# Cross-attention on one core: where scores, turned probabilities and projection units stand in TensorE's order

## The edit

In TensorE's order the scores of head 2 go between the turn of head 0 and its weighted values, and the scores of head 3 directly behind these. The turn of head 1 then comes ahead of the first projection unit. From there on each head's two units of the output projection (`out_of(h, 0)` and `out_of(h, 1)`) stand around the weighted values of the next head, and the turn of head h + 2 follows the second. ScalarE's and VectorE's orders are rewritten to go with it: exponentials and maxima of heads 2 and 3 come earlier, and the weight splits are spread between the copies. No instruction is added or removed.

```diff
--- before.py
+++ after.py
@@ -719,17 +719,34 @@
                 splits_to(begin + 2)
                 exponent(1)
                 queries(1)
-                for h in range(HEADS):
-                    n = HEADS * l + h
-                    act.wait_ge(pt_done, n + 1)
+                def turned_probs(h):
+                    act.wait_ge(pt_done, HEADS * l + h + 1)
                     nc.scalar.activation(probs_t[:, h % 2, :, :], ps[:, 6, :].rearrange("p (m t) -> p m t", t=T),
                                          ACT.Copy).then_inc(pt_ready, 1)
-                    act.wait_ge(pv_done, n + 1)
+
+                def hi_of_head(h):
+                    act.wait_ge(pv_done, HEADS * l + h + 1)
                     nc.scalar.activation(xs[:, 2 * h:2 * h + 2, :], ps[:, 7, :].rearrange("p (b t) -> p b t", t=T),
                                          ACT.Copy).then_inc(at_hi, 1)
-                    if h + 2 < HEADS:
-                        exponent(h + 2)
-                    splits_to(gemms[("o", l, 0)]["first"] + 2 * h + 1)
+
+                begin = gemms[("o", l, 0)]["first"]
+                turned_probs(0)
+                splits_to(begin + 1)
+                exponent(2)
+                hi_of_head(0)
+                turned_probs(1)
+                exponent(3)
+                splits_to(begin + 2)
+                hi_of_head(1)
+                splits_to(begin + 3)
+                turned_probs(2)
+                splits_to(begin + 4)
+                hi_of_head(2)
+                splits_to(begin + 5)
+                turned_probs(3)
+                splits_to(begin + 6)
+                hi_of_head(3)
+                splits_to(begin + 7)
                 splits_to(gemms[("o", l, 1)]["end"])
                 if l == 0:
                     splits_to(gemms[("v", 1, 0)]["end"] - 1)
@@ -1233,15 +1250,26 @@
                 divide(0)
                 maximum(1)
                 splits_to(gemms[("q", l, 1)]["end"])
-                for h in range(HEADS):
-                    if h + 1 < HEADS:
-                        divide(h + 1)
+                def lo_of_head(h):
                     dve.wait_ge(at_hi, HEADS * l + h + 1)
                     tt(xs[:, 8 + 2 * h:10 + 2 * h, :], ps[:, 7, :].rearrange("p (b t) -> p b t", t=T),
                        xs[:, 2 * h:2 * h + 2, :].bitcast(F32), ALU.subtract).then_inc(at_ready, 1)
-                    if h + 2 < HEADS:
-                        maximum(h + 2)
-                    splits_to(gemms[("o", l, 0)]["first"] + 2 * h + 1)
+
+                begin = gemms[("o", l, 0)]["first"]
+                divide(1)
+                splits_to(begin + 1)
+                maximum(2)
+                lo_of_head(0)
+                maximum(3)
+                divide(2)
+                divide(3)
+                splits_to(begin + 2)
+                lo_of_head(1)
+                splits_to(begin + 4)
+                lo_of_head(2)
+                splits_to(begin + 6)
+                lo_of_head(3)
+                splits_to(begin + 7)
 
                 rest = layer_norm(3 * l + 1, [paired_source(("o", l, c), 2 * l * c) for c in range(2)], x_tok,
                                   [lambda c=c: evacuated(dve, ("o", l, c)) for c in range(2)])
@@ -1824,16 +1852,18 @@
 
                 by_feature(("q", l, 1), *x_hl, hook=lambda n: scores(n - gemms[("q", l, 1)]["first"])
                            if n - gemms[("q", l, 1)]["first"] < 2 else None)
-                for h in range(HEADS):
-                    turn_probs(h)
-                    if h == 1:
-                        out_of(h - 1, 1)
-                    weighted(h)
-                    if h > 1:
-                        out_of(h - 1, 1)
+                turn_probs(0)
+                scores(2)
+                weighted(0)
+                scores(3)
+                turn_probs(1)
+                for h in range(HEADS - 1):
+                    out_of(h, 0)
+                    weighted(h + 1)
+                    out_of(h, 1)
                     if h + 2 < HEADS:
-                        scores(h + 2)
-                    out_of(h, 0)
+                        turn_probs(h + 2)
+                out_of(HEADS - 1, 0)
                 out_of(HEADS - 1, 1)
                 if l == 0:
                     by_token(("v", 1, 0), *mem_hl, hook=turn_inside(1, ("v", 1, 0)))
```

## What the kernel has to compute

```python
def cross_attention(x, mem, wq, wk, wv, wo):
    bsz, seq, _ = x.shape
    q = (x @ wq).reshape(bsz, seq, N_XHEADS, XHEAD_DIM)
    k = (mem @ wk).reshape(bsz, -1, N_XHEADS, XHEAD_DIM)
    v = (mem @ wv).reshape(bsz, -1, N_XHEADS, XHEAD_DIM)
    scores = jnp.einsum('bshd,bmhd->bhsm', q, k) * (XHEAD_DIM ** -0.5)
    probs = jax.nn.softmax(scores.astype(jnp.float32), axis=-1).astype(v.dtype)
    out = jnp.einsum('bhsm,bmhd->bshd', probs, v).reshape(bsz, seq, D_MODEL)
    return out @ wo

for l in range(DEPTH):          # DEPTH 2, D_MODEL 1024, SEQ 256
    y = hybrid_mixer(x, ...)
    x = layer_norm(ALPHA * x + y, ln_mix_g[l], ln_mix_b[l])
    y = cross_attention(x, mem, xa_wq[l], xa_wk[l], xa_wv[l], xa_wo[l])
    x = layer_norm(ALPHA * x + y, ln_xa_g[l], ln_xa_b[l])
    y = swiglu_ffn(...) if l % 2 == 0 else moe_ffn(...)
    x = layer_norm(ALPHA * x + y, ln_ffn_g[l], ln_ffn_b[l])
```

## Where the time went without the edit

| what | value |
| --- | --- |
| median of 3 runs | 1765.95 us (1758.63 to 1768.19) |
| profiled execution | 1760.54 us, span 1758.7 us |
| TensorE busy (PE) | 1695.3 us, 96% of the span |
| VectorE busy (DVE) | 1471.3 us, 84% |
| ScalarE busy (ACT) | 1093.0 us, 62% |
| share of the chain that ended last | PE 83%, DVE 8%, ACT 1%, DMA 1% |
| layer 0, 249 to 291 us | PE busy 38.96 of 42.00 us |
| layer 1, 695 to 738 us | PE busy 35.53 of 43.00 us |

### One profiled run, no edit

The page is one execution under the profiler, slowest core; times in us unless marked ns, Lnnn a source line. Parts: engine busy times, 40 slices in busy tenths (PEclk is TensorE's granted clock), DMA queues, the critical chain, the costliest instruction groups (busy, mean ns, idle before and its releaser), DMA issues.

```text
span 1758.7 us, 24645 instructions
## 1 busy us (share of the span) xinstructions
PE 1695.3 (96%) x9660; PEld 1450.4 (82%) x9660; DVE 1471.3 (84%) x1680; ACT 1093.0 (62%) x1153; POOL 161.3 (9%) x192
## 2 busy tenths in 40 slices
PE   7977999999999999899999999999999999999996
PEld 7967897999999889678888888888888888888785
DVE  7998857695579785669989999898899899898898
ACT  5423344434343544357787787877777777877774
POOL 1000001991004000000000000000000000000100
PEclk9999999999999999889999999999999999999999
DMA  9534454656654554369999999999999999999995
GB/s 329 161 113 144 151 180 151 226 180 195 188 156 139 174 192 171 105 209 375 370 379 369 362 373 375 369 361 378 378 355 377 376 370 356 380 378 361 398 359 220
DMA packets 171356, 491.72 MB, mean 280 GB/s; under 512 B 15089, under 2 KB 17153, under 8 KB 171105
## 3 DMA queue, kind: packets, MB, share of 16 engines
q1 hardware_dynamic: 165200, 468.25, 73.9%
q0 software_dynamic: 5616, 19.73, 3.1%
q10 hardware_dynamic: 416, 2.10, 0.3%
HBM read 484.25 MB, written 5.77 MB: 279 GB/s over the span
## 4 chain that ended last, share of the span: by engine, by line
PE 83%; DVE 8%; ACT 1%; issue 1%; DMA 1%; DVEq 0%; ACTq 0%
PE ps L1951 35%; PE ps L1956 17%; PE ps L1582 5%; PE ps L1583 5%; PE ps L1587 5%; PE ps L1600 3%; PE ps L1601 3%; PE ps L1605 3%; DVE w_lo L843 2%; PE ps L1941 1%; PE ps L1813 1%; PE ps L1791 1%; DVE wave L1001 1%; DVE tiny L1066 1%; DMA raw<-in_moe_w 1%
## 5 line engine op out<-in xcount | busy, mean ns | idle before, releaser
L843 DVE TENSOR_TENSOR w_lo<-raw,w_hi 128x1024 fp32r<-128x1024 f32 x889 | 1086.1, 1250 | 216.7 <-ACT w_hi L579 126.0
L781 ACT ACTIVATE w_hi<-raw 128x1024 fp32r<-128x1024 f32 x672 | 701.1, 1060 | 149.2 <-PE ps L1956 137.9
L1951 PE MATMUL ps<-w_hi,xe 128*128 128x512 f32 x1792 | 495.0, 398 | 0.2 <-ACT w_hi L781 0.2
L1951 PEld LDWEIGHTS ps<-w_hi,xe 128*128 128x128 f32 x1792 | 334.4, 188 | 78.7 <-ACT w_hi L781 0.7
L579 ACT ACTIVATE w_hi<-raw 128x1024 fp32r<-128x1024 f32 x217 | 228.7, 1059 | 267.8 <-PE ps L1587 157.0
L1956 PE MATMUL ps<-w_lo,xe 128*128 128x512 f32 x896 | 282.6, 396 | 0.3 <-DVE w_lo L843 0.2
L1582 PE MATMUL ps<-xs,w_hi 128*128 128x256 f32 x1024 | 255.8, 287 | 13.0 <-ACT w_hi L579 8.8
L1583 PE MATMUL ps<-xs,w_hi 128*128 128x256 f32 x1024 | 252.9, 284 | 0.0
L1951 PE MATMUL ps<-w_hi,het 128*128 128x512 f32 x896 | 248.7, 399 | 0.0
L1582 PEld LDWEIGHTS ps<-xs,w_hi 128*128 128x128 f32 x1024 | 197.9, 193 | 15.7 <-DVE xs L860 7.3
L1956 PEld LDWEIGHTS ps<-w_lo,xe 128*128 128x128 f32 x896 | 168.1, 188 | 42.8 <-DVE w_lo L843 2.5
(11 more groups left out here) (388 smaller groups left out, 1571.5 us busy)
## 6 DMA issues: line engine op xcount, KB each, us to landing
raw<-in_moe_w SPq DMA_DIRECT2D x675, 512.0 KB, 5.5
raw<-in_ffn_w SPq DMA_DIRECT2D x66, 512.0 KB, 4.2
raw<-in_w_in SPq DMA_DIRECT2D x48, 512.0 KB, 4.1
raw<-in_xa_wv SPq DMA_DIRECT2D x16, 512.0 KB, 3.8
raw<-in_xa_wk SPq DMA_DIRECT2D x16, 512.0 KB, 3.7
raw<-in_w_out SPq DMA_DIRECT2D x16, 512.0 KB, 3.8
raw<-in_xa_wq SPq DMA_DIRECT2D x16, 512.0 KB, 4.4
raw<-in_xa_wo SPq DMA_DIRECT2D x16, 512.0 KB, 5.0
```

The source lines that it names most:

```text
L781: nc.scalar.activation(w_hi[:, m % SPLIT, :], raw[:, m % RAW, :], ACT.Copy).then_inc(hi_ready, 1)
L843: tt(w_lo[:, n % SPLIT, :], raw[:, n % RAW, :], w_hi[:, n % SPLIT, :].bitcast(F32), ALU.subtract).then_inc(lo_ready, 1)
L1951: mm(ps[:, banks + h_, :], x(k0 + i), wh[:, i, 512 * h_:512 * h_ + 512], start=(first_ and i == 0 and x is x_hi), stop=False, skip_group_c ...
```

## Forecast, written ahead of the run

TensorE was taken to bound the stretch and what follows; 1.88 us of waits and two pauses of about 0.2 us vanish, about 2.3 us a layer: 1765.95 - 4.6 = 1761.4 us. Predicted 1761 us, range 1754 to 1768.

## Timing with the edit

The edit hardly moved the run time (-0.17%).

The changed kernel takes 1758.82 us (median of 20 runs, 1754.97 to 1761.58) against 1761.12 us for the kernel before (20 runs, 1758.63 to 1768.19). The ratio, worked out from all runs and not from the two medians, is 0.9983, 95% interval 0.9975 to 0.9990, which is 3.0 us less (1.8 to 4.4). The first three runs of the kernel before, whose median was 1765.95 us, lay high in its own spread.

What follows compares the result with a forecast made beforehand.

Steps and rivals of the forecast that it cites:

- a saving of about 4.6 us: Both attention layers: waits for ScalarE's copy of turned probabilities shrink, about 2.3 us saved a layer, 4.6 us for both.
- The point of 1761 us: Whole kernel: 1765.95 us less the 4.6 us saved in the attentions gives 1761.4 us, or 0.26%.
- "No gain" in head 0: Head 0's weighted values in each layer: idle goes from 1.16 to about 1.2 us despite head 2's scores as filler.
- 0.7 us of idle ahead of head 2's scores: Head 0's gap: these scores need the second half of the queries, copied by 696.62 us; turns are issued by about 695.9.
- the longer chain through exponentials and values: First projection unit: a weight split and head 2's exponentials precede the copy of head 0's values; about 0.5 us idle.
- What follows is bound by TensorE as well, so it reaches the end: Behind the attentions: TensorE bounds the rest, so the whole 4.6 us arrives in the kernel's time.
- The strongest way to a slower kernel: Attention, both layers: copies land behind weight splits, TensorE waits 2.8 us in two heads; about 1776 us. Slower over 0.5%: 0.04.

## Looking back

### Why the prediction was right, and where its steps were off

The prediction said 1761 us, no change by more than 0.5%, and a saving of about 4.6 us. Measured are 1758.82 us and a ratio of 0.9983 (0.9975 to 0.9990), 3.0 us less. Range and direction hold. The range, 1754 to 1768 us, holds the time of the kernel before as well, so the time alone does not confirm the mechanism; the traces do. The point of 1761 us says little of the saving, since it was counted from 1765.95 us, the median of three runs, and 20 runs gave 1761.12. And that a saving of 4.6 us comes as near to 3.0 as it does is in part luck: two terms were off, in opposite ways, 0.9 us too little in the attentions and 2.5 us of them that did not arrive.

**The cause of the saving.** TensorE no longer waits for ScalarE's copy of the turned probabilities ahead of a head's weighted values. Before, it waited 3.04 us a layer in three heads (1.16, 1.19 and 0.69 us). After, work stands in the gap and no such wait is left; the stretch from head 0's turn to the last projection group fell from 37.11 to 34.36 us in layer 1 and from 37.08 to 34.36 us in layer 0. With the turns of heads 2 and 3 put back directly ahead of their weighted values, and all else new, each of the two waits came back with 0.69 us, the stretch grew from 34.36 to 36.20 us, and the kernel took 1763.26 us, a ratio of 1.0001 to the kernel before, where the full change has 0.9981 on the same chip. So the projection units placed behind these two turns carry two thirds of the gain. The rest, by subtraction, is what the early scores of heads 2 and 3 and the new orders of the other engines bring; these two were not taken apart.

**"No gain" in head 0: the term was too pessimistic.** The prediction kept 0.7 us of idle ahead of head 2's scores, which wait for the copy of the queries; measured 0.68. It added 0.5 us for the longer chain through exponentials and values ahead of the first projection unit. That idle is 0.3 us at most: the unit starts 704.12 - 703.46 = 0.66 us after head 1's turn, where 703.88 - 703.53 = 0.35 us is usual. So head 0's idle goes from 1.16 to about 1.0 us and not to 1.2. That is half of what the sum lacks; the rest are pauses of 0.1 to 0.2 us at the joints, which went too. A layer saves 2.7 us, not 2.3, so 5.5 us in all and not 4.6.

**"What follows is bound by TensorE as well, so it reaches the end": this step failed in part.** Of 5.5 us, 3.0 arrived and 2.5 are missing. With the new order in layer 0 alone the kernel saved 2.8 us (ratio 0.9984), with it in layer 1 alone 2.5 us (0.9986), each close to its layer's 2.7. TensorE's waits behind 766 us are the same within 0.4 us. What differs is the clock, for which the prediction had no term. It shows in two places.

Behind layer 1's attention TensorE stands idle for 6.28 us in the norm, and after it the experts' start runs at 1.2 GHz: 24 us long with one layer in the new order, 27 us in the profile before, 30 us with both (twice) and with the turns put back. From the last projection group to the end that makes 1024.6 to 1027.7 us for one and the same program, and 0.7 to 1.5 us of the missing 2.5.

The larger part goes with the mean granted clock of the whole execution. On one chip 9 of 33 runs of the kernel before were at 0.981 to 0.982, with 1765.4 us on average, and 24 at 0.983 to 0.986, with 1761.4 us. All 11 runs of the changed kernel there were at 0.980 to 0.982, with 1759.1 us. At the same low clock the new order is 6.3 us faster, which has room for the whole 5.5 us; over all runs it is 3.4 us faster, since the kernel before is mostly in the better group. The kernel with the two turns put back fits in: its attentions are still 1.8 us shorter in all than before the change, its ratio shows nothing of it, and 8 of its 11 runs were at the low clock. In the profiles the mixer of layer 0 (100 to 200 us) shows 14 us at the half clock before and 28 and 26 us in the changed kernel. Why a change behind the mixer goes with a lower clock in it stays open, and no run held the mixer's clock fixed.

That the clock decides the length of the part behind layer 1's attention was tested by keeping TensorE busy through the norm and the routing with matmuls that nobody reads. In the old order that held the clock (1.00 from 730 to 770 us), and the part took 1021.7 us in place of 1026.2. In the new order the same additions, reached 3.9 us earlier in the execution, let it fall to 0.79 in the profiled run, and there the part took 1031.0 us. By their mean clock seven of its twelve runs went that way. The five others were 4.6 us faster on average than the nine runs of the old order with the same additions; they were picked by their clock.

The strongest way to a slower kernel, that copies would come late behind weight splits in ScalarE's order, did not happen. The split of 1.06 us does stand ahead of the copy of head 2's turned probabilities, but that copy starts at 712.66 us and its reader at 714.62, so the projection unit of about 2.8 us covers both. Its price of about 1776 us was also not what its terms give: four waits of 2.8 us on 1765.95 us make 1777 us, and on the forecast 1761.4 us 1772.6.

The Trainium skill, TensorE: Matmul & The Clock Gate, in What's actually happening, says that the window in which the clock gate looks at activity runs freely and does not restart with a kernel, so that the moment of a change varies from run to run. The traces agree in part: the same 6.28 us of idle was followed by 24, 27 or 30 us at the half clock, but the changed kernel gave 30 us both times that it was profiled, so that not all of the difference is one from run to run.

### What to carry to other kernels

When a result makes a round trip to another engine, put independent work of at least the trip's length between the request and its use: here a turn, its copy and the next matmul cost 0.7 to 1.2 us of idle, and one projection unit of 2.8 us or the 1.7 us of another head's scores hid it, though 0.68 us of a wait of the scores' own, for the copy of the queries, came in front of them. Move only the request (the turn) if the rest is in place, and check that the copying engine has nothing in front of it that waits for the filler to end.

Before a small local saving is counted to the end, look for the next place where TensorE stands idle long enough for its clock to fall. Here one and the same stage behind such an idle ran 24 to 30 us at the half clock and took 1024.6 to 1027.7 us to the end, a spread as large as what one layer saved. Compare the stretch itself in the trace, and the total over many runs, together with their mean granted clock: runs at equal clock showed 6.3 us where all runs showed 3.4.

### What the runs showed of the hardware that was not expected

The time at the half clock behind an idle of TensorE is not a function of that idle: 6.28 us of it, followed by the same work, gave 24, 27 and 30 us in six profiles of five orders. What decides between them was not found.

A nearly full TensorE can still lose its clock. With the idle of the norm filled to pauses of 0.38 and 1.42 us, one order had full clock through the stretch in its profile (1.00) and mean clocks of 0.988 to 0.993 in all nine runs. The other, with the same pauses, fell to 0.79 in its profile and, by the mean clock, in seven of twelve runs. The additions cost more there, since some of them ran at half rate: twelve of them took 4.31 us in place of 3.00. The runs of this one kernel took 1760.99 to 1764.72 us in the seven and 1750.89 to 1755.29 us in the five.

The mean granted clock of a whole execution differed between two kernels that differ only in the order of one stage: 0.980 to 0.982 in all 11 runs of one, 0.983 to 0.986 in 24 of 33 runs of the other on the same chip.
